# Weight pieces of the last products used whole in full precision, a rotation in four wider GpSimd operations, and new instruction orders

### What is the reference?

```python
def _layer(x, p_i, w_in, ...):          # x [1, 1024, 1024], p_i [1, 1024, 256]
    h = x @ w_in
    (ra_q, ra_k, ra_v, ra_z, gd_qkv, gd_beta, gd_a, gd_z,
     ns_q, ns_kc, ns_vc, ns_ks, ns_vs, ns_kw, ns_vw, ns_gate, ns_z, merge) = _split(h, IN_SPLITS)
    o_a = _group_norm(_retention(ra_q, ra_k, ra_v)) * jax.nn.silu(ra_z)          # rotary on q and k
    o_b = _rms_norm(_gated_delta_net(...), gdn_norm_w) * jax.nn.silu(gd_z)
    o_c = _nsa(ns_q, ns_kc, ns_vc, ...) * jax.nn.silu(ns_z)                      # sparse attention
    g_a, g_b, g_c = jnp.split(jax.nn.sigmoid(merge), 3, axis=-1)
    mixed = g_a * (o_a @ w_br_a) + g_b * (o_b @ w_br_b) + g_c * (o_c @ w_br_c)
    sub = mixed @ w_out
    ple = jax.nn.sigmoid(x @ w_ple_gate) * (p_i @ w_ple)
    return _layer_norm(ALPHA * x + sub + ple, ln_g, ln_b)
def _rotary(x):                          # x [b, s, heads, 128]
    x1, x2 = x[..., 0::2], x[..., 1::2]
    return jnp.stack([x1 * cos - x2 * sin, x1 * sin + x2 * cos], axis=-1).reshape(x.shape)
```

### Which lines change?

Pieces of ple, of branch 2 and of the output product join WHOLE. Their left operands are then read raw: p as loaded, and the turned rows as ScalarE copies them out of PSUM once (o_raw, m_raw), so that the last three turns have no high and low parts. A rotation of two key tiles runs as four GpSimd operations of 2x2x64 = 256 columns, with the table of both tiles broadcast over the heads, instead of eight of 128 columns. The event tables of all engines are new throughout; a few of their lines are shown. The number of turn banks becomes a parameter and stays 1. ScalarE also waits for the earlier evacuations ahead of each vs group's own. The hunks left out replace bank_t[:] by t_bank(ev), which is the same bank.

```diff
@@ -58,7 +58,7 @@
 RING = 7
 RING_ORDER = (4, 5, 0, 1, 2, 3, 6)
 HALF_UNIT = UNIT // 2
-NACC, NA, ND = 2, 2, 3
+NACC, NA, ND, NTB = 2, 2, 3, 1
 AHEAD = 4
 WARM_UP = 7
@@ -69,7 +69,7 @@
               "rv1 gk0 gk1 vs gv0 gv1 cc rk1 rk0 rv0 kk vw gq0 gq1".split())
 RET_ORDER = ((0, 0), (0, 1), (1, 1), (1, 0))
 JOBS = "nq rq gz rz nz m3 m2 m0 m1 m4 m5 br00 br01 br10 br11 pg0 ple0 pg1 ple1 br20 br21 out0 out1".split()
-WHOLE = {n: "13" for n in ("rz", "gz", "nz", "m0", "m1", "m2", "m3", "pg0", "pg1")}
+WHOLE = {**{n: "13" for n in ("rz", "gz", "nz", "m0", "m1", "m2", "m3", "pg0", "pg1")}, "ple0": "0", "ple1": "0", "br20": "01", "br21": "01", "out0": "0123", "out1": "0123"}
 BRANCHES = range(3)
@@ -151,88 +151,85 @@
...
-    turn.0.4 p3 E.1 p1 G.1 turn.0.5 E.2 p1 G.2 p2 E.3 p1 turn.0.6 G.3 p4 turn.0.7 p21 RS.0.0 p9 RS.0.1 p3 Z.0.0 Z.1.0 U.0.0
-    W.0.0 Z.2.0 U.1.0 W.1.0 Z.3.0 U.2.0 W.2.0 Z.0.1 U.3.0 W.3.0 Z.1.1 U.0.1 Z.2.1 U.1.1 V.0 Z.3.1 U.2.1 S.0 U.3.1 p1 KS.1 p2 V.1
-    noT.3 p2 oT.2 p13 mT.0 p2 mT.1 p7
+    G.0 p1 E.1 p1 G.1 turn.0.5 p1 E.2 p1 G.2 p2 E.3 turn.0.6 G.3 p5 turn.0.7 p13 RS.0.0 p15 RS.0.1 p10 Z.0.0 Z.1.0 p1 U.0.0
+    W.0.0 Z.2.0 U.1.0 W.1.0 U.2.0 Z.3.0 W.2.0 Z.0.1 U.3.0 U.0.1 W.3.0 Z.1.1 Z.2.1 p1 V.0 U.1.1 U.2.1 S.0 Z.3.1 p2 U.3.1 p1 KS.1
+    noT.3 p3 oT.2 p14 mT.0 p1 mT.1 p7
...
-    own_split.62 p1 own_split.63 own_split.64 own_split.65 own_split.66 mT.0 own_split.67 own_split.68 mT.1 own_split.69
-    own_split.70 own_split.71 own_split.72 own_split.73
+    mT.0 mT.1
...
-    sub.0 Eg.0 Eg.1 ke.0 Eg.2 Eg.3 rot.0.0.0 rot.0.0.1 rot.0.1.0 rot.0.1.1 B.0 B.1 B.2 B.3 sub.1 Eg.4 Eg.5 ke.1 Eg.6 Eg.7 Eg.8
+    sub.0 Eg.0 Eg.1 Eg.2 ke.0 Eg.3 rot.0.0.0 rot.0.0.1 rot.0.1.0 rot.0.1.1 B.0 B.1 B.2 B.3 sub.1 Eg.4 Eg.5 Eg.6 ke.1 Eg.7 Eg.8
...
@@ -276,9 +273,14 @@
 Z_NUMBER = {ev: n for n, ev in enumerate(Z_ORDER)}
 
 
+def whole_turn(ev):
+
+    return ev[:2] == ("oT", 2) or ev[0] == "mT"
+
+
 def to_dve(ev):
 
-    return ev[0] in ("oT", "mT") or (ev[0] == "turn" and ev[2] >= HEADS)
+    return (ev[0] in ("oT", "mT") and not whole_turn(ev)) or (ev[0] == "turn" and ev[2] >= HEADS)
 
 
 T_ORDER = [ev for ev in ORDER["pe"] if ev[0] in ON_T]
...
@@ -455,6 +457,7 @@
         cmp_s, cmp_pn, ties = part(8 * HS, NH, NC), part(9 * HS, NH, NC), part(10 * HS, 2, 16, 16)
         beats = part(9 * HS, 2, 16, 16)
         br_tmp = part(14 * HS, HS)
+        o_raw, m_raw = part(12 * HS, HEADS, P), part(8 * HS, KD, P)
         o_t, o_parts = part(9 * HS, 2, 3, P), part(10 * HS + 2 * P, 3 * P)
         p_raw = part(15 * HS, 2, P)
         win_mask, vc = part(17 * HS, WINK), part(17 * HS + WINK, 2 * DH)
...
@@ -686,11 +692,10 @@
                             src = rq_raw.rearrange("p (h e n) -> p h e n", h=HEADS, e=2)[:, :, e]
                             ins = pool.tensor_tensor(rot_tmp[:, n], src, cos_sin[:, NT - 1:NT, f].broadcast_to([P, HEADS, P // 2]), ALU.mult)
                         else:
-                            for j in range(2):
-                                t = HT * ev[1] + 2 * ev[3] + j
-                                src = rot_raw[:, j].rearrange("p (h e n) -> p h e n", h=2, e=2)[:, :, e]
-                                ins = pool.tensor_tensor(rot_tmp[:, n, 2 * j:2 * j + 2], src,
-                                                         cos_sin[:, t:t + 1, f].broadcast_to([P, 2, P // 2]), ALU.mult)
+                            t = HT * ev[1] + 2 * ev[3]
+                            src = rot_raw[:].rearrange("p j (h e n) -> p j h e n", h=2, e=2)[:, :, :, e]
+                            table = cos_sin[:, t:t + 2, f].rearrange("p (j o) n -> p j o n", o=1).broadcast_to([P, 2, 2, P // 2])
+                            ins = pool.tensor_tensor(rot_tmp[:, n].rearrange("p (j h) n -> p j h n", j=2), src, table, ALU.mult)
                     ins.then_inc(rot_parts, 1)
                     n_rot += 1
                 elif kind == "ke":
...
@@ -792,7 +797,15 @@
                         pe.wait_ge(tail_free if to_vector(g - NACC) else acc_free, FREED[g - NACC])
                     if not shared(g) and whole(u):
 
-                        pe.wait_ge(x_whole_loaded, 16)
+                        left = {"ple": p_raw, "br": o_raw, "out": m_raw}.get(name, x_whole)
+                        if name == "ple":
+                            pe.wait_ge(late_loaded, 16 * len(late_consts))
+                        elif name == "br":
+                            pe.wait_ge(t_free_act, T_FREED[T_AT["oT", 2]])
+                        elif name == "out":
+                            pe.wait_ge(t_free_act, T_FREED[T_AT["mT", j // 2]])
+                        else:
+                            pe.wait_ge(x_whole_loaded, 16)
                         pe.wait_ge(own_loaded[slot_of(u)], 16 * (u // RING + 1))
                         raw = ring_slot(w_raw, x_raw, u).rearrange("p (k n) -> p k n", n=HS)
                     elif not shared(g):
@@ -829,7 +842,7 @@
                                          k == 0, k == KD - 1)
                     elif whole(u):
                         for k in range(2):
-                            last = mm(bank, x_whole[:, 2 * j + k], raw[:, k], start=j == 0 and k == 0, stop=j == len(us) - 1 and k == 1,
+                            last = mm(bank, left[:, 2 * j + k], raw[:, k], start=j == 0 and k == 0, stop=j == len(us) - 1 and k == 1,
                                       skip_group_check=True)
                     else:
                         if name == "ple" and what == 0:
@@ -1093,6 +1106,7 @@
                 if to_vector(g):
                     return
                 if name == "vs":
+                    act.wait_ge(acc_free, g)
                     act.wait_ge(vs_ready, HT * half + what + 1)
                     act.sem_inc(acc_free, 1)
                     return
...
@@ -1286,10 +1300,16 @@
                     act.activation(flat(o_t[:, i % 2]), a_bank(ev)[:, 0:3 * P], ACT.Copy).then_inc(a_free, 1)
                 elif kind == "oT":
                     act.wait_ge(t_full, T_AT[ev] + 1)
-                    act.activation(flat(o_hi[:]), bank_t[:], ACT.Copy).then_inc(o_hi_done, 1)
+                    if whole_turn(ev):
+                        act.activation(flat(o_raw), t_bank(ev), ACT.Copy).then_inc(t_free_act, 1)
+                        continue
+                    act.activation(flat(o_hi[:]), t_bank(ev), ACT.Copy).then_inc(o_hi_done, 1)
                 elif kind == "mT":
                     act.wait_ge(t_full, T_AT[ev] + 1)
-                    act.activation(flat(m_hi[:, 4 * ev[1]:4 * ev[1] + 4]), bank_t[:], ACT.Copy).then_inc(m_hi_done, 1)
+                    if whole_turn(ev):
+                        act.activation(flat(m_raw[:, 4 * ev[1]:4 * ev[1] + 4]), t_bank(ev), ACT.Copy).then_inc(t_free_act, 1)
+                        continue
+                    act.activation(flat(m_hi[:, 4 * ev[1]:4 * ev[1] + 4]), t_bank(ev), ACT.Copy).then_inc(m_hi_done, 1)
 
             st.chain(act.activation(ln_std[:], q_std[:, 0:1], ACT.Sqrt))
             act.wait_ge(ln_var_ready, 1)
...
@@ -1678,12 +1698,16 @@
                     dve.wait_ge(acc_free, evacuated("nz", 1))
                     dve.tensor_tensor(o, o, z[:, 2].rearrange("p (g h n) -> p h g n", g=2, n=DH)[:, i], ALU.mult).then_inc(mix_ready[2], 1)
                 elif kind == "oT":
+                    if whole_turn(ev):
+                        continue
                     dve.wait_ge(o_hi_done, BRANCHES.index(ev[1]) + 1)
-                    dve.tensor_tensor(flat(o_lo[:]), bank_t[:], flat(o_hi[:]).bitcast(F32), ALU.subtract).then_inc(t_free_dve, 1)
+                    dve.tensor_tensor(flat(o_lo[:]), t_bank(ev), flat(o_hi[:]).bitcast(F32), ALU.subtract).then_inc(t_free_dve, 1)
                 elif kind == "mT":
+                    if whole_turn(ev):
+                        continue
                     part = slice(4 * ev[1], 4 * ev[1] + 4)
                     dve.wait_ge(m_hi_done, ev[1] + 1)
-                    dve.tensor_tensor(flat(m_lo[:, part]), bank_t[:], flat(m_hi[:, part]).bitcast(F32), ALU.subtract).then_inc(t_free_dve, 1)
+                    dve.tensor_tensor(flat(m_lo[:, part]), t_bank(ev), flat(m_hi[:, part]).bitcast(F32), ALU.subtract).then_inc(t_free_dve, 1)
 
             st.wait()
             st.chain(dve.bn_aggr(ln_mv[:], ln_stats[:]))
```

More of the change, by code:

```diff
@@ L162 @@
[L162 to L165 removed]
+    warm p17 turn.0.0 p3 turn.0.1 p5 turn.0.2 p4 turn.0.3 p9 knT.0.0 p1 knT.0.1 p1 knT.0.2 p2 knT.0.3 p1 turn.0.4 p1 Dc.0 E.0 p1
@@ new lines @@
+    G.0 p1 E.1 p1 G.1 turn.0.5 p1 E.2 p1 G.2 p2 E.3 turn.0.6 G.3 p5 turn.0.7 p13 RS.0.0 p15 RS.0.1 p10 Z.0.0 Z.1.0 p1 U.0.0
+    W.0.0 Z.2.0 U.1.0 W.1.0 U.2.0 Z.3.0 W.2.0 Z.0.1 U.3.0 U.0.1 W.3.0 Z.1.1 Z.2.1 p1 V.0 U.1.1 U.2.1 S.0 Z.3.1 p2 U.3.1 p1 KS.1
+    p2 V.1 p1 S.1 p2 KS.2 p2 V.2 p1 S.2 p2 KS.3 p2 V.3 p2 S.3 turn.1.0 p1 turn.1.1 p2 turn.1.2 p3 turn.1.3 p5 Dc.1 E.4 p5
+    knT.1.0 p1 knT.1.1 p1 knT.1.2 p1 knT.1.3 p1 G.4 turn.1.4 E.5 p1 G.5 p2 E.6 p1 G.6 turn.1.5 p3 E.7 p1 G.7 turn.1.6 E.8 p1
```

(63 more changed lines are left out.)

53 lines of the change are left out of this document (12 added, 41 removed).

### What did one profiled run look like?

One profiled execution on the slowest core, in us unless ns is written; L12 is line 12 of the kernel. 1 busy time (PEld: TensorE's weight loads), 2 busy tenths in 40 slices (PEclk: granted clock), 3 DMA queues, 4 the chain that ended last, 5 costly groups with the idle time before them and its releaser, 6 DMA issues.

```text
span 558.3 us, 8513 instructions; the slowest of 8 cores (549.8 to 558.3 us)
## 1 busy us (share of the span) xinstructions
PE 518.5 (93%) x3263; PEld 430.6 (77%) x3263; DVE 391.4 (70%) x749; ACT 267.9 (48%) x392; POOL 83.4 (15%) x103
## 2 busy tenths in 40 slices
...
GB/s 201 124 305 99 77 82 70 95 133 115 192 128 2 76 74 66 89 76 72 26 144 194 114 123 132 124 76 265 258 236 237 245 291 141 228 198 159 301 258 38
DMA packets 47640, 81.80 MB, mean 147 GB/s; under 512 B 26992, under 2 KB 28016, under 8 KB 47216
## 3 DMA queue, kind: packets, MB, share of 16 engines
...
## 4 chain that ended last, share of the span: by engine, by line
PE 68%; DVE 11%; DMA 9%; ACT 7%; issue 3%; SPq 1%; DVEq 0%; ACTq 0%
PE acc L749 14%; PE acc L751 13%; PE acc L750 13%; DMA w_raw_sb<-units 5%; PE acc L832 4%; DVE w_both_sb L1360 2%; DVE mg_sb L1382 2%; ACT w_both_sb L1180 2%; PE bank_t L772 2%; PE bank_d L1046 2%; PE bank_a L1052 2%; PE bank_a L1061 2%; PE acc L816 1%; PE bank_a L898 1%; PE bank_d L980 1%
## 5 line engine op out<-in xcount | busy, mean ns | idle before, releaser
L1360 DVE TENSOR_TENSOR w_both_sb<-w_raw_sb,w_both_sb 128x1024 fp32r<-128x1024 f32 x79 | 97.2, 1247 | 45.0 <-ACT w_both_sb L1180 43.8
L1180 ACT ACTIVATE w_both_sb<-w_raw_sb 128x1024 fp32r<-128x1024 f32 x79 | 82.2, 1054 | 50.6 <-DMA w_raw_sb<-units 41.7
L749 PE MATMUL acc<-w_both_sb,x_hi_sb 128*128 128x256 f32 (+1 forms) x294 | 93.3, 317 | 7.1 <-DVE x_lo_sb L1351 4.1
L749 PE MATMUL acc<-x_hi_sb,w_both_sb 128*128 128x512 f32 (+2 forms) x224 | 89.5, 400 | 0.0
L751 PE MATMUL acc<-w_both_sb,x_lo_sb 128*128 128x256 f32 (+1 forms) x294 | 89.1, 303 | 0.0
L750 PE MATMUL acc<-w_both_sb,x_hi_sb 128*128 128x256 f32 (+1 forms) x294 | 89.1, 303 | 0.0
L751 PE MATMUL acc<-x_hi_sb,w_both_sb 128*128 128x512 f32 (+2 forms) x224 | 83.5, 373 | 0.0
L750 PE MATMUL acc<-x_lo_sb,w_both_sb 128*128 128x512 f32 (+2 forms) x224 | 83.4, 372 | 0.0
L749 PEld LDWEIGHTS acc<-w_both_sb,x_hi_sb 128*128 128x128 f32 x294 | 58.0, 197 | 13.3 <-issue 7.4
L750 PEld LDWEIGHTS acc<-w_both_sb,x_hi_sb 128*128 128x128 f32 x294 | 58.1, 198 | 2.2 <-issue 1.2
L751 PEld LDWEIGHTS acc<-w_both_sb,x_lo_sb 128*128 128x128 f32 x294 | 58.0, 197 | 1.7
...
## 6 DMA issues: line engine op xcount, KB each, us to landing
...
```

What stands on the lines that cost most here:

```text
L749: mm(dst, left_hi, right_hi, start=first, stop=False, skip_group_check=True)
L1180: act.activation(w_h, w_r, ACT.Copy).then_inc(w_hi_done, 1)
L1360: dve.tensor_tensor(w_l, w_r, w_h.bitcast(F32), ALU.subtract).then_inc(w_split, 1)
```

### How fast was the old version?

| what | value |
|---|---|
| time, median of 3 runs | 560.4 us (558.57 to 570.99) |
| the profiled execution's own time | 560.15 us |
| its span, slowest core (all: 549.8 to 558.3) | 558.3 us |
| TensorE (PE) busy | 518.5 us (93%) |
| VectorE (DVE) busy | 391.4 us (70%) |
| ScalarE (ACT) busy | 267.9 us (48%) |
| GpSimd (POOL) busy | 83.4 us (15%) |
| DMA | 81.80 MB, mean 147 GB/s |
| chain that ended last | PE 68%, DVE 11%, DMA 9%, ACT 7% |

### What happened to the run time?

New time over old: 1.0054, so slower.

The changed kernel takes 563.4 us (median of 9 runs) and the kernel before 559.9 us in the same runs: ratio 1.0054, 95% interval 1.0036 to 1.0072. By the ratio that is 3.0 us slower, where 558.5 us were forecast. The medians count every run, also those that the chip slowed on one die (up to 601 us); the ratio leaves these out.

The account below looks back on a forecast made before the run. TensorE was taken to set the time, busy for 518 of 558 us. From 560.4 us: +4.3 added work, -4.1 idling removed, +0.7 new wait, -1 rotation, -1.8 new order, giving 558.5 us, range 552 to 565.

Parts of the forecast that it names:

- The new orders: TensorE's idle time outside the tail, about 28 us: new places for rotation and small products gain 1 to 2 us.
- The sign of the forecast: For the new event orders, outside the tail: a gain, of 1 to 2 us, with a wide margin either way.
- Whole pieces in the tail: Last 50 us: 14 pieces unsplit add 4.3 us to TensorE and remove about 4.1 of idling; even within 2 us.
- a new wait: In the tail, TensorE waits about 0.7 us for ScalarE's copy of the first turned half of the mixed rows.
- the forecast's four stretches: Between 528 and 548 us TensorE idles 1.24, 0.84, 0.79 and 1.24 us, 4.1 in all; nearly all comes back.
- The rotation: GpSimd: 32 operations of about 0.77 us instead of 64, saving 10 us there and perhaps 1 us on the path.
- The way to the other side: Added 4.3 us stand in full, weights fall behind, small products wait: 566 us; slower by over 2% had chance 0.03.
- a late weight stream: Part of the slower case of 566 us: the stream of weights falls behind after the late constants.

Follow-up runs that it names:

- the tail alone: The kernel before with the 14 pieces of ple, branch 2 and the output product used whole, in the old orders and with the old rotation: ratio 0.9981, 556.6 us.

### Why was the prediction wrong?

The main cause of the measured loss is the new event order behind part 182 of TensorE's 266, and in it the place around the pieces of gz (parts 196 to 211). With whole tail pieces and the wide rotation kept and only the orders from there on taken from the kernel before, the kernel took 554.2 us, ratio 0.992 to the kernel before; with the new orders only from there on it took 567.2 us, ratio 1.015. Counted as start-to-start time of its matmuls beyond their usual spacing, TensorE loses 9.3 us at that place in the changed kernel and 2.0 in the one before; all kernels with the old orders there and their parts left alone lose 1.9 or 2.0, those with the new ones 9.3 or more. The small products there stand so close together that they wait for results of VectorE, ScalarE and GpSimd.

- **The new orders, counted as a gain of 1 to 2 us.** This step failed: the orders lost some 4 us on balance (ratio 1.005 with them, 0.998 with the whole tail pieces in the old orders), and around gz TensorE loses 7.3 us more than before. The step took the idle time of TensorE outside the tail as something to be won back, and did not read the table. Two things stood in the full tables: the small products from the compressed scores to the turned probabilities (ncs, RqT, RS2, qnT, AT, qdT, ncT) have 1 part of projections between them where they had 5, and the last product of the delta rule (V.7), which lets the raw own rows be loaded, comes 4 parts later. On the slowest core three of them wait 2.0, 0.3 and 0.8 us: for VectorE's copy of the compressed keys, for the own queries that GpSimd and VectorE rotate, and for ScalarE's copy of the turned ones. The rotation alone takes GpSimd 4.0 us there. The granted clock then falls to its half level for 9.4 us in parts 200 to 211 (mean of the cores; none before), and the weight stream stops, 0 GB/s between 400 and 404 us. That bunching alone can cost this much is shown on the kernel before: with its own small products bunched in the same way, and one exchange on ScalarE to go with it, it went up by 1.2%.
- **The first part of the new orders** did gain. With the new orders ahead of part 182 and the old behind the ratio was 0.992, and 0.998 with the whole tail pieces in the old orders throughout; with the new orders behind it was 1.005 with the new ones ahead as well and 1.015 with the old ones ahead. That is 3.4 and 5.4 us (the first pair differs in the rotation too). The sign of the forecast was right for this part, and its size was under-estimated; the loss behind it was not seen.
- **Whole pieces in the tail, counted as even (4.3 us added, 4.1 removed, 0.7 of a new wait).** The mechanism held. Added were 14 x 0.35 = 5.0 us, by the start-to-start spacing of the records where nothing holds them up (0.429 us for each of four, 0.227 for each of six). The removed waits and slow restarts were larger than 4.1 (the forecast's four stretches left out 548 to 552 us, where TensorE stood idle for 0.75 more): with the tail alone the stretch from pg0 to the last matmul fell from 39.15 to 37.71 us, so 6.4 us were removed. In the full change the one new wait of 0.7 us appeared as forecast, for ScalarE's copy of the first turned half of the mixed rows, and the stretch took 38.54 us. In the old orders that turn stands one part further ahead of the output product, and the wait is not there: another cost of the new orders. The whole pieces alone measured 0.9981 (0.9959 to 1.0002). The Trainium skill, page "FP8 and Floating Point Precision", section "TensorE Precision Notes", says that true FP32 takes four passes through the array; the trace agrees: one product of full precision is two records of 0.429 us, 3.8 times the 0.227 us of an fp32r product.
- **The rotation, counted as 1 us on the path.** An operation of 256 columns took 892 ns, or 950 in the kernel before with only the rotation changed, not 770; GpSimd saved 5.8 us there instead of 10: the time of one operation was under-estimated. The end did not move measurably (1.0007, 0.9981 to 1.0033); a gain of 1 us lies just inside that interval, so this term is neither shown nor excluded.
- **The way to the other side** that was named put the added tail work in full and a late weight stream first, and waits in the chain of small products last. The added work was outweighed, and TensorE waited for no load in the tail; the waits in the small products did happen, but ahead of the tail.

How such a loss divides between the waits and the fall of the clock shows in the kernel before with its small products bunched, where the clock fell on two of the eight cores only, for 6.8 us. From part 196 to part 212 the other six cores needed 38.1 us at full clock, these two 40.1, and every core of the kernel before 33.4: 4.7 us for the bunch and 2.0 for the clock. The Trainium skill, page "TensorE: Matmul & The Clock Gate", section "Terms", counts the penalty as the throttled time times the share of pulses taken away. By that rule, an estimate, the 6.8 us would cost 3.4, where the trace shows 2.0; and the 9.4 us at half clock of the changed kernel would cost 4.7. What they did cost there was not measured apart and stays open. In the changed kernel with the small products spread and the raw own rows loaded earlier the time at half clock fell to 2.1 us and the place still lost 9.6; the three cores whose clock never fell there needed 42.2 us from part 196 to part 212, where the changed kernel has 43.8 with the last product of the delta rule (0.9) in it.

So no single wait is the cause there. In the changed kernel the small products were spread on TensorE, then the raw own rows loaded earlier, then both, and each time another wait ended last: the ratios to the kernel before were 1.020, 1.011 and 1.011. Only the old order of all engines together removed the loss. VectorE's order was not moved by itself, and remains untested. The traces point to it: it makes the copy for the longest of the three waits 11 us later than the order of before, and with the products spread the longest waits that are left (2.2 and 1.7 us) are for its splits.
